# A two-layer hybrid backbone step: first norm in chunks between modulation groups, fewer semaphore clears at barriers, small inputs on ScalarE's queue, own waits only where read

### What is the reference?

```python
def trunk_layer(x, cond, lp, layer, pos, ssd_init, rwkv_init, ctx_k, ctx_v):
    mod = (jax.nn.silu(cond) @ lp['ada_w'] + lp['ada_b']).reshape(-1, 1, 6 * D_MODEL)
    sh1, sc1, g1, sh2, sc2, g2 = jnp.split(mod, 6, axis=-1)
    h = rmsnorm(x, lp['norm1_g']) * (1.0 + sc1) + sh1
    (xbc, z, dt_raw, r, k, v, xw, xa, xg, qa, ka, va) = jnp.split(h @ lp['w_in'], IN_SPLITS, axis=-1)
    y_ssd, st_ssd = ssd_branch(xbc, z, dt_raw, lp, ssd_init)
    y_rwkv, st_rwkv = rwkv_branch(r, k, v, xw, xa, xg, lp, rwkv_init)
    y_att, k_att, v_att = diff_attn_branch(qa, ka, va, lp, layer, pos, ctx_k, ctx_v)
    x = x + g1 * (jnp.concatenate([y_ssd, y_rwkv, y_att], axis=-1) @ lp['w_out'])
    h = rmsnorm(x, lp['norm2_g']) * (1.0 + sc2) + sh2
    x = x + g2 * hier_moe(h, lp)
    return x, k_att, v_att, st_ssd, st_rwkv
```

### What does the change do?

- In a layer's head, the sum of squares comes after the first modulation group; `x * rs` is computed while the later groups run. Modulation, split into high and low parts, and the first projection column block then go chunk by chunk.
- The `dt` columns take the 12 weight columns as the stationary side, after projection slot 0, and are transposed after slot 1.
- GpSimd clears 3 semaphores at the first barrier and 15 at each later one; the others are cleared while the experts run.
- The 40 small input transfers of a layer move from SyncE to ScalarE: those of layer 0 before the first barrier, those of the next layer at expert block 11.
- Many `do(...)` become `go(...)`, which counts but does not wait; a wait stands where the result is read.

```diff
+            def go(ins, name):
+                cnt[name] = cnt.get(name, 0) + 1
+                ins.then_inc(S[name], 1)
...
-            clear(0)
+            clear(0, [S[n] for n in before_layers])
...
                 g.wait_ge(stored, l * 128 + 128)
-                clear(l + 1)
+                g.sem_inc(S["passed"], 1)
+                g.wait_ge(S["bank_full"], table["up3"].n + 1)
+                g.wait_ge(S["s_moe"], 4)
+                g.wait_ge(S["hid_ready"], 4)
+                g.wait_ge(S["place_ready"], 1)
+                for s in till_experts:
+                    g.sem_clear(s)
+                clear(l + 1, till_end)
...
 # TensorE
-                for q in range(ADA_EARLY):
-                    ada_rows(q)
+                ada_rows(0)
                 b = claim("sum1")
                 for c in range(KD):
                     pe.wait_ge(S["stats_sq"], c + 1)
                     i = mm(b[:, 0:NT], ones, sq8[:, c, :], c == 0, c == KD - 1)
                 full(i)
+                ada_rows(1)
+                ada_rows(2)
...
-                b = claim("ada")
-                for q in range(ADA_EARLY):
-                    i = ada_turn(q, b, 8 * q)
-                full(i)
-                pe.wait_ge(S["h_ready"], KD)
...
-                for t in range(TT):
+                arb, b = claim("ar3"), claim("ada")
+                ada_half(3, 0, arb)
+                for q in range(3):
+                    ada_turn(q, b, 8 * q)
+                ada_half(3, 1, arb)
+                full(ada_turn(3, b, 24))
+                def dt_products():
+                    pe.wait_ge(S["h_ready"], KD)
...
+                    b = claim("dtr")
                     for c in range(KD):
-                        i = mm(b[:, 12 * t:12 * t + 12], hv[:, c, P * t:P * t + P], wdt[:, c, :], c == 0, c == KD - 1)
-                full(i)
+                        i = mm(b[0:12, 0:NT], wdt[:, c, :], hv[:, c, :], c == 0, c == KD - 1)
+                    full(i)
...
                             for c in range(KD):
+                                if n == 0 and o == 0:
+                                    pe.wait_ge(S["hlo_in"], c + 1)
...
+                    if n == 0:
+                        dt_products()
+                    if n == 1:
+                        dt_turn()
...
 # VectorE
+                v.wait_ge(S["h_part"], 1)
+                for c in range(KD):
+                    go(TTT(hv[:, c, :], x_t[:, c, :], rs[:, :], ALU.mult), "x_ready")
...
-                for c in range(KD):
-                    do(TTT(hv[:, c, :], x_t[:, c, :], rs[:, :], ALU.mult), "x_ready")
-                    do(TS(hv[:, c, 0:P], hv[:, c, 0:P], gs[:, c, 1:2], mod[:, SH1 + c, 1:2], ALU.mult, ALU.add), "hc_ready")
-                v.wait_ge(S["hhi_in"], 1)
-                do(TTT(hin_lo, hv, hin_hi, ALU.subtract), "hlo_in")
+                for c in range(KD + 1):
+                    if c < KD:
+                        go(TS(hv[:, c, 0:P], hv[:, c, 0:P], gs[:, c, 1:2], mod[:, SH1 + c, 1:2], ALU.mult, ALU.add), "hc_ready")
+                    if c > 0:
+                        v.wait_ge(S["hhi_in"], c)
+                        go(TTT(hin_lo[:, c - 1, :], hv[:, c - 1, :], hin_hi[:, c - 1, :], ALU.subtract), "hlo_in")
...
 # ScalarE
+            small_inputs(0)
             b = filled("cond")
...
+                for c in range(KD + 1):
+                    if c < KD:
+                        go(act(hv[:, c, P:NT], hv[:, c, P:NT], ACT.Identity, scale=gs[:, c, 0:1], bias=mod[:, SH1 + c, 0:1]), "h_ready")
+                    if c > 0:
+                        a.wait_ge(S["h_ready"], c)
+                        a.wait_ge(S["hc_ready"], c)
+                        go(act(hin_hi[:, c - 1, :], hv[:, c - 1, :], ACT.Copy), "hhi_in")
...
                     if e + 2 < BLOCKS:
                         staged(e + 2)
+                    if e == 11:
+                        a.wait_ge(S["gp_ready"], 6)
+                        small_inputs(l * -1 + (DEPTH - 1))
...
                             if lv < 6:
                                 b = filled(f"X{s}{lv}{g4}")
-                                do(act(m_x[:, g4], b[:, 0:384].rearrange("p (i t) -> p i t", i=3), ACT.Copy), "emptied_a")
+                                go(act(m_x[:, g4], b[:, 0:384].rearrange("p (i t) -> p i t", i=3), ACT.Copy), "emptied_a")
```

More of the change, by code:

```diff
@@ L160, in ada @@
         return ([(f"at{q - 1}", "v")] if q > ADA_EARLY else []) + [(f"ar{q}", "a")]
-    jobs = [(f"ar{q}", "a") for q in range(ADA_EARLY)]
-    jobs += [("sum1", "a"), ("prmA", "v"), ("prmB", "v"), ("sst", "v"), ("rst", "v"), ("kct", "v"), ("ada", "v"), ("dt", "v")]
-    for slot in IN_SLOTS:
+    jobs = [("ar0", "a"), ("sum1", "a"), ("ar1", "a"), ("ar2", "a")]
+    jobs += [("prmA", "v"), ("prmB", "v"), ("sst", "v"), ("rst", "v"), ("kct", "v")] + [("ar3", "a"), ("ada", "v")]
+    for n, slot in enumerate(IN_SLOTS):
         for name, _ in slot:
             jobs += [("va0", "a"), ("va1", "a")] if name == "va" else [(name, "a")]
+        jobs += {0: [("dtr", "v")], 1: [("dt", "v")]}.get(n, [])
     csr = lambda t: [(f"csr{t}{i}", "a") for i in range(3)]
@@ L424, in build @@
                  "lam_pre lam_exp qk_sq qk_rs qk_ready sc_max sc_exp w_ready o_ready att_done kk_sq kk_max kk_rs "
-                 "lora_ready decay_pre decay_exp f_ready nw_ready x1_ready xt_ready s0_ready rwkv_y bon_in gn_c gn_rs y_ready "
+                 "lora_ready decay_pre decay_exp f_ready x1_ready xt_ready s0_ready rwkv_y bon_in gn_c gn_rs y_ready "
                  "x2_ready h2_part h2_ready rt_pre rt_exp gate_ready out_free xin_in rwkv_st zx s_moe "
-                 "hc_ready hc2_ready kx_ready rho_ready hhi_in hlo_in hi_in lo_in mask_in l2_masked m1_masked m2_masked ht_hi ht_lo hot_ready pos_ready tab_ready pad_zero y_zero iota_in pick_ready gate_rows gp_ready hg_v stage_in hid_ready place_ready ys_hi tok_done sn_rs on_rs passed").split()
+                 "hc_ready hc2_ready kx_ready rho_ready lt_ready xt0_ready hhi_in hlo_in hi_in lo_in l2_masked m1_masked m2_masked ht_hi ht_lo hot_ready pos_ready tab_ready pad_zero y_zero iota_in pick_first pick_ready gate_rows gp_ready stage_in hid_ready place_ready ys_hi tok_done sn_rs on_rs passed").split()
         S = {n: ctx.enter_context(nc.semaphore(n)) for n in names}
-        cleared = [S[n] for n in names if n not in ("par_in", "bc_in", "init_in", "wsmall_in", "xin_in")]
+        before_layers = ("bank_full", "emptied_v", "emptied_a")
+        in_experts = before_layers + ("v_chain", "a_chain", "tab_ready", "stage_in", "s_moe", "hid_ready", "place_ready", "gp_ready", "ys_hi",
+                                      "pad_zero", "y_zero", "hg_v")
+        kept = ("par_in", "bc_in", "init_in", "wsmall_in", "xin_in", "tok_done", "passed")
+        till_experts = [S[n] for n in names if n not in in_experts + kept]
+        till_end = [S[n] for n in names if n in in_experts]
         ring_full = [ctx.enter_context(nc.semaphore(f"ring_full{i}")) for i in range(RING)]
@@ L473, in _ @@
                 before = l * LAYER_SLOTS
[L474 to L514, removed]
@@ L570, in _, with clear @@
         def _(g):
-            def clear(i):
+            def clear(i, which):
                 g.wait_ge(engine_done, i * 3 + 3)
                 g.sem_inc(gone_on, 1)
-                for s in cleared:
+                for s in which:
                     g.sem_clear(s)
                 g.sem_inc(go_on, 1)
-            clear(0)
+            clear(0, [S[n] for n in before_layers])
             with g.Fori(0, DEPTH) as l:
@@ L724, in _, with dt_turn @@
                 full(o)
-                b = claim("ada")
-                for q in range(ADA_EARLY):
-                    i = ada_turn(q, b, 8 * q)
-                full(i)
-                pe.wait_ge(S["h_ready"], KD)
[L732 to L735, removed]
-                for t in range(TT):
-                    for c in range(KD):
-                        i = mm(b[:, 12 * t:12 * t + 12], hv[:, c, P * t:P * t + P], wdt[:, c, :], c == 0, c == KD - 1)
-                full(i)
+                arb, b = claim("ar3"), claim("ada")
[6 more added lines that the diff above has]
+                    pe.wait_ge(S["h_ready"], KD)
+                    pe.wait_ge(S["hc_ready"], KD)
+                    pe.wait_ge(S["wsmall_in"], l * 48 + 48)
+                    pe.sem_inc(S["passed"], 1)
+                    b = claim("dtr")
+                    for c in range(KD):
+                        i = mm(b[0:12, 0:NT], wdt[:, c, :], hv[:, c, :], c == 0, c == KD - 1)
+                    full(i)
+                def dt_turn():
+                    pe.wait_ge(S["emptied_v"], table["dtr"].count)
+                    b = claim("dt")
+                    for t in range(TT):
+                        i = tr(b[:, 12 * t:12 * t + 12], dt_rows[:, P * t:P * t + P], 12)
+                    full(i)
                 for n, parts in enumerate(IN_SLOTS):
-                    if n == 0:
```

(111 more changed lines are left out.)

120 lines of the change are left out of this document (47 added, 73 removed).

### What does the profiler show before the change?

One profiled execution on the slowest core, in us unless ns is written; L12 is line 12 of the kernel. 1 busy time (PEld: TensorE's weight loads), 2 busy tenths in 40 slices (PEclk: granted clock), 3 DMA queues, 4 the chain that ended last, 5 costly groups with the idle time before them and its releaser, 6 DMA issues.

```text
span 1868.7 us, 30921 instructions
## 1 busy us (share of the span) xinstructions
PE 1622.5 (87%) x11861; PEld 1369.7 (73%) x11861; DVE 931.0 (50%) x1758; ACT 528.1 (28%) x918; POOL 26.3 (1%) x29
## 2 busy tenths in 40 slices
PE   4799886789998799999877998876999897999995
PEld 2499643388894499999827994444988755999995
DVE  1443476766774535322415528658766726352223
ACT  0333535443330221111104334454243203211112
POOL 0000000000000010000000000000000000100000
PEclk8799988889999899999987998987999998999997
DMA  7533342200001239998551433412000101799950
GB/s 232 182 94 119 115 145 81 90 1 2 6 2 33 90 112 294 293 295 291 152 178 32 124 113 113 146 36 91 2 6 2 34 26 65 233 295 294 297 166 34
DMA packets 193530, 229.69 MB, mean 123 GB/s; under 512 B 15320, under 2 KB 179040, under 8 KB 193248
## 3 DMA queue, kind: packets, MB, share of 16 engines
q1 hardware_dynamic: 191872, 221.79, 37.4%
q0 software_dynamic: 1072, 2.88, 0.5%
q10 hardware_dynamic: 432, 2.96, 0.5%
HBM read 224.72 MB, written 2.88 MB: 122 GB/s over the span
## 4 chain that ended last, share of the span: by engine, by line
PE 73%; DVE 15%; ACT 6%; issue 3%; SPq 1%; POOLq 0%; DMA 0%; ACTq 0%; DVEq 0%; POOL 0%
PE ps L624 60%; PE ps L628 4%; PE ps L630 4%; PE ps L629 4%; ACT ar_a L1801 3%; PE ps L636 1%; ACT ar_b_r L1801 1%; DVE ar_a L1537 1%; DVE h_t L1527 1%; DVE ar_a L1538 1%; DVE h_t L1539 1%; ACT h_t L1801 0%; DVE h_t L1636 0%; DVE h_t L1284 0%; ACT y_t L1801 0%
## 5 line engine op out<-in xcount | busy, mean ns | idle before, releaser
L624 PE MATMUL ps<-h_t,ring 128*128 128x128 f32 x2688 | 306.9, 275 | 5.1 <-ACT h_t L1801 5.1
L624 PEld LDWEIGHTS ps<-h_t,ring 128*128 128x128 f32 x2688 | 303.4, 192 | 5.5 <-issue 5.5
L624 PE MATMUL ps<-y_t,ring 128*128 128x128 f32 (+1 forms) x1600 | 243.0, 311 | 10.4 <-DVEq L1229 10.4
L624 PEld LDWEIGHTS ps<-y_t,ring 128*128 128x128 f32 x1600 | 203.4, 193 | 46.7 <-issue 14.6
L624 PE MATMUL ps<-ring,scond 128*2 128x256 f32 x768 | 188.3, 407 | 40.4 <-DVE ar_a L1365 14.2
L1801 ACT ACTIVATE ar_a<-ps 128x384 f32<-128x384 f32 (+4 forms) x178 | 85.3, 479 | 480.9 <-PE ps L624 395.2
L624 PEld LDWEIGHTS ps<-ring,scond 128*2 128x2 f32 x768 | 66.5, 89 | 155.1 <-issue 55.0
L1744 DVE TENSOR_TENSOR ar_a<-ps,ar_a 128x256 f32<-128x256 f32 x42 | 17.8, 424 | 246.8 <-ACT ar_a L1801 246.8
L1801 ACT ACTIVATE h_t<-ps 128x384 f32<-128x384 f32 (+1 forms) x180 | 89.2, 495 | 181.7 <-PE ps L624 181.7
L624 PE MATMUL ps<-h_t,ar_a 128*128 128x128 f32 x1152 | 138.4, 276 | 0.0
L624 PEld LDWEIGHTS ps<-h_t,ar_a 128*128 128x128 f32 x1152 | 133.1, 192 | 0.7
(11 more groups left out here) (308 smaller groups left out, 2154.7 us busy)
## 6 DMA issues: line engine op xcount, KB each, us to landing
ring<-in_moe_w SPq DMA_DIRECT2D x126, 1024.0 KB, 5.5
ring<-in_ada_w SPq DMA_DIRECT2D x48, 1024.0 KB, 5.3
ring<-in_w_in SPq DMA_DIRECT2D x24, 1024.0 KB, 5.6
ring<-in_w_out SPq DMA_DIRECT2D x8, 1024.0 KB, 5.0
cst<-shape_constants ACTq DMA_DIRECT2D x1, 1991.0 KB, 9.2
out<-ar_a POOLq DMA_DIRECT2D x3, 512.0 KB, 3.0
ar_a<-in_x_sample SPq DMA_DIRECT2D x1, 1024.0 KB
ring<-in_w_in SPq DMA_DIRECT2D x2, 512.0 KB, 4.1
```

The source lines that it names most:

```text
L624: return pe.matmul(out, lhsT, rhs, start=start, stop=stop)
```

### What were the times without the change?

| what | value |
| --- | --- |
| time, median of 3 | 1872.12 us |
| profiled execution | 1870.35 us, span 1868.7 us |
| PE (TensorE matmul) busy | 1622.5 us, 87% of the span |
| DVE (VectorE) busy | 931.0 us, 50% |
| ACT (ScalarE) busy | 528.1 us, 28% |
| DMA | 229.69 MB, mean 123 GB/s |
| chain that ended last | PE 73%, DVE 15%, ACT 6%, issue 3% |
| mean granted TensorE clock | 0.926 of full speed |

### Faster or slower?

The edit saved 2.6% of the run time.

The changed kernel takes 1822.99 us (median of 4 runs, 1817.21 to 1824.76), beside 1871.76 us for the kernel before: a ratio of 0.9735, 95% interval 0.9711 to 0.976. That is 48.8 us faster. A second set of 4 runs, on another chip, gave 1820.54 us (ratio 0.9737, 0.9714 to 0.976).

What follows compares the result with a forecast made beforehand. TensorE was taken to bound the kernel, the change acting where it stands still: 1872 - 8 - 7.5 (barriers) - 7 (start) - 17 (norm) - 7 (own waits) + 5 (experts) = 1830.5 us. Forecast 1831 us, 8 in 10 between 1815 and 1849 us.

Steps and rivals of the forecast that it cites:

- Barriers: Between layers and at the end: with 3 or 15 clears, 0.5 to 1 us of clearing; 8 and 7.5 us less.
- The start: Before the first matmul: ScalarE issues 40 small transfers, matmul near 23 instead of 26.9 us, 2.7 us weight wait gone; 7 us less.
- The norm: Before each layer's input projection: input scaled early, chunks about 1.2 us apart, 8 wide products; 8.5 us a layer, 17 us less.
- Own waits: TensorE's 35.6 + 23.7 us behind ScalarE and the triangular blocks' VectorE chain; copies start 0.60 us apart; 7 us less.
- The expert stage: ScalarE held some 20 us by issuing against one block's 10.7 us, one block of slack; 2.5 us a layer, 5 us added.
- The strongest way to a slower kernel: 20 us of issuing lost whole in both expert stages and at the start, chunked norm gaining nothing: near 1880 us; slower 0.03.

### Why the prediction came out right, and which of its terms did not

The prediction was 1831 us, and the kernel takes 1822.99 us, 48.8 us less than before; direction and range held. That the total came within 8 us of the forecast is luck in large part, because large errors of opposite sign met: the two ways in which VectorE came to hold TensorE up less were worth some 38 us where 7 us stood in the sum, and the start and the expert stages, with the small transfers on ScalarE, came out 20.3 us slower where the sum had 2 us gained. Measured, the gain has four parts and one loss (differences to runs with a part put back are taken by their ratios to the kernel before):

- VectorE's operations issued without a wait for their own end: with all own waits put back the kernel took 1847.0 us, 26 us more than the changed one; with ScalarE's alone it took 1824.2 us, 3.7 us more. This is the largest part.
- The restructured head of each layer: from the first modulation matmul to the end of the input projection, both layers together need 323.7 instead of 351.6 us. Of these 27.9 us, 6.4 us came back with the own waits, so the head itself gives 21.5 us.
- The barriers between the layers and at the end, with 14 clears instead of 99: 12.6 us.
- The order in which VectorE reads PSUM banks while it builds the triangular blocks: 11.7 us, what the triangular stage still gained with the own waits in place; TensorE's wait behind that chain fell by 10.5 us of it.
- Against them, the issuing of small transfers on ScalarE: the expert stages became 19.7 us longer and the start 3.3 us. With it back on SyncE the kernel took 1797.71 us, 24 us less.

26 + 21.5 + 12.6 + 11.7 - 19.7 - 3.3 is 48.8 us, where 48.8 us were measured. So close a fit is chance as well: the 26 us are a difference of times, the rest comes from one profiled execution each, and in those the own waits come to some 30 us.

In the prediction's own terms, in us gained:

| term | forecast | measured |
| --- | --- | --- |
| barriers between the layers and at the end | 15.5 | 12.6 |
| start, with the 2.7 us wait for weights | 7 | -0.6 |
| norm, without that wait and without own waits | 17 | 18.8 |
| own waits | 7 | 26 |
| order of the triangular chain | not in the sum | 11.7 |
| expert stages | -5 | -19.7 |
| sum | 41.5 | 48.8 |

Point by point:

- Barriers. Forecast: 8 us less between the layers and 7.5 us at the end, with 0.5 to 1 us of clearing left. TensorE's wait between the layers fell from 12.5 to 6.2 us and the last one from 8.65 to 2.36 us: 12.6 us against 15.5 us. Right in mechanism, over-sized. By the last barrier a clear costs 0.074 us, (8.65 - 2.36) / (99 - 14), so all 99 took 7.3 us, and dropping 85 of them could not give 8 or 7.5 us. The 14 that are left take 1.0 us; another 1.3 us at the end and 5.2 us between the layers are not clearing and stayed.
- The start. Forecast: 7 us less, since ScalarE would issue its 40 transfers in about 20 us, as SyncE did, and the first modulation matmul would come near 23 us instead of 26.9 us. It came at 30.21 us, 3.3 us later than before. The rows that the 20 us were read from show 24: SyncE's first small transfer stands at 9.23 us and its next weights at 33.23 us. (20 us is what it took between the layers, from 900.87 to 921.13 us.) With 24 us the same working gives 27 us, and no gain but the wait for weights. ScalarE then issued for 26.6 us: the two narrow router transfers, 0.44 and 1.09 us on SyncE before, took it 4.53 and 3.71 us, while the convolution weights took it 0.57 us and SyncE 3.82 us. So the second step that failed is to carry an issue time over to another engine and another moment. What lengthened the two was not isolated; the DMA moved 309 GB/s from 19.7 to 28.0 us, while ScalarE issued them, and 49 GB/s from 31.2 to 33.0 us, while SyncE had before. With the transfers on SyncE the first matmul started at 19.73 us, and the first barrier kept TensorE 1.35 us instead of 8.41 us.
- The norm. Forecast: 8.5 us a layer, 17 us. Measured: 16.8 and 11.1 us, 27.9 us, 2.7 us of it the old wait for weights and 6.4 us own waits; the 18.8 us that are left are near the forecast. The pieces were right: standstill 10.72 to 2.85 us, narrow products 10.39 us to wide ones of 5.32 us. The forecast's own pieces make 12.7 us a layer, so its 8.5 us leaves 4.2 us that it does not spell out, stalls between chunks by its talk of their pace. Those did not come: the first chunk came 2.85 us after the modulation as forecast, but the chunks came 0.91 us apart, not 1.2 us, and matmuls at the low clock (0.50 of full speed, 0.32 us each, three a chunk) never waited for them. The measured pieces make 12.9 us and layer 1 gained 11.1 us; where the other 1.8 us went was not followed. When the projection waited for all eight chunks the kernel took 1831.36 us, 9.5 us more.
- Own waits. Forecast: 7 us, out of the 35.6 us behind ScalarE's copies and 23.7 us behind the triangular chain. Here the prediction was most wrong. Its one price was that of ScalarE's copies (0.60 us apart at 0.48 us each); VectorE's operations had none, and the 7 us do not follow from either. ScalarE's share is 3.7 us or nothing, and TensorE's wait behind its copies went only from 35.6 to 34.4 us, though the copies do start 0.38 us apart now. VectorE's share is about 22 us: in the triangular chain a 128x384 operation costs 0.47 instead of 0.59 us, and with all own waits back the stages lengthen wherever VectorE holds TensorE up, by 12.4 us in the triangular stage. The profile before shows a gap of 0.03 us between VectorE's operations. That gap is a quarter of the 0.12 us; the rest is that an operation can start before the one in front has run out, which rows of operations that wait do not show.
- The triangular chain's order was not in the sum at all. Before, TensorE stood twice 1.84 us in each later chain for a bank that VectorE would read four operations on. With own waits in place and the new order, the stage needed 446.0 us against 457.7 us: 11.7 us.
- The expert stage. Forecast: a loss of 2.5 us a layer, 5 us, as TensorE had one block of slack against 20 us of issuing. Those two figures give 20 - 10.7 = 9.3 us a layer and not 2.5 us; no reason for the lower one is given. Measured: 19.7 us. ScalarE was held 24 us, TensorE stood 6.3 and 6.6 us and then took 1.9 and 1.7 us longer for 32 matmuls, the granted clock being 0.73 and 0.86; with the transfers back on SyncE the stage needed 15.4 us less. Most of the rest is the clock as well: the first 128 matmuls of layer 0 took 17.48 instead of 14.55 us. Why the clock was low just there is not settled; with the transfers on SyncE it was so too (17.50 and 15.97 us in the two layers), so the issuing is not the cause.

The strongest way to a slower kernel, 20 us lost in full to the issuing in each place and no gain from the chunks, did not come: about a third of ScalarE's 24 us was lost in each expert stage, and the chunks gained. Its price of 1880 us was too low by the forecast's own terms: 1872 - 15.5 - 7 + 40 is 1889.5 us before the start is counted, unless the 10 us of the wide products are kept.

### What carries over to other kernels?

Where VectorE's short operations lie on the path, a wait after each costs more than the visible gap (0.12 against 0.03 us here); wait where the result is read, and let operations that do not depend on each other stand next to each other. Read PSUM banks first and compute on the copies later: in the triangular stage that order alone was worth as much as the waits, 11.7 against 12.4 us. Before moving DMA issues to a compute engine, multiply their count by the issue time and hold it against the time between that engine's own results: 24 us against 10.7 us stopped TensorE. On SyncE, which computes nothing, the same issues cost one wait of 6.2 us for weights, at the start.

### What did the runs show of the hardware?

- Two VectorE operations without a wait between them overlap by about 0.08 us: each is busy 0.55 us and they start 0.47 us apart (128x384 float32). ScalarE's copies of the same shape, busy 0.49 us each, start 0.38 us apart without own waits and 0.61 us apart before; that is worth 3.7 us or nothing in the whole kernel, since TensorE sets their pace.
- Clearing a semaphore on GpSimd takes 0.074 us: the last barrier kept TensorE 8.65 us with 99 clears and 2.36 us with 14, the first one 8.41 us with 99 and 1.35 us with 3 (transfers on SyncE).
- Issuing the same small transfer costs an engine between 0.44 and 4.53 us, by engine and moment (the router's group columns: SyncE 0.44 us, ScalarE 1.12 to 1.32 us among the experts, 4.53 us at the start). The long one is not always ScalarE's: the convolution weights took SyncE 3.82 us at the start and 0.38 us between the layers, and ScalarE 0.57 us.
- The granted clock at the start of the experts differs between layers with like work in front of it. In layer 0 of the changed kernel it was 0.88 in the 27 us before the experts and 0.57 in their first 7 us; in layer 1 it was 0.89 and then 1.00. Before the change layer 0 had 0.84 and 1.00. With all own waits put back the first 128 matmuls took 14.55 us in both layers. So a clock of 0.88 in front does not tell what follows, and what decides it is not shown here. The low one costs 2.9 us, 17.48 against 14.55 us for the first 128 matmuls. From the windows of the changed kernel (stretch, length, busy time of each engine with counts, granted clock, DMA share, GB/s):

```profile
621.00:648.00 27.00, 21.88 (x121) 20.93 (x121) 17.91 (x49) 6.95 (x13) 4.04 (x2) 0.88 0.00 1
648.00:655.00 7.00, 7.00 (x37) 7.00 (x38) 0.00 (x0) 1.06 (x1) 2.15 (x1) 0.57 0.01 2
1511.60:1538.60 27.00, 21.75 (x120) 20.80 (x120) 18.40 (x49) 6.95 (x13) 3.72 (x2) 0.89 0.00 1
1538.60:1545.60 7.00, 6.97 (x62) 6.97 (x63) 0.00 (x0) 1.06 (x1) 2.47 (x1) 1.00 0.28 74
```

and of the kernel before:

```profile
651.00:678.00 27.00, 23.67 (x120) 22.61 (x120) 16.16 (x42) 6.96 (x13) 3.90 (x2) 0.84 0.00 1
678.00:685.00 7.00, 6.99 (x62) 6.99 (x63) 0.00 (x0) 1.06 (x1) 2.29 (x1) 1.00 0.29 72
```
